# Decoder layer on eight cores: layernorm moved one stage later, its casts on GpSimd, the softmax reciprocal on ScalarE

## The diff under test

The mixer's layernorm of unit u-2 becomes a fourth stream of loop unit u; before, the layernorm of unit u-1 ended the third one. Both casts of a layernorm in the mixer and in attention are issued on GpSimd (`pool`); the two FFNs keep theirs on VectorE. In attention the layernorm of a group is split into two of 256 tokens and becomes a stream of its own one group later, so that the last loop step runs one beside the last output projection. The softmax reciprocal on VectorE becomes exp(-ln(sum)) on ScalarE. A flat view of the scratch `zsq` makes its slice contiguous at 256 tokens.

```diff
-        def layernorm(t0, n, gcol, bcol):
+        zsq_flat = zsq.rearrange("p c t -> p (c t)")
+
+        def layernorm(t0, n, gcol, bcol, cast_eng="dve"):
+            zsq = zsq_flat[:, :KC * n].rearrange("p (c t) -> p c t", c=KC)
             tok = slice(t0, t0 + n)
...
-            P.op("dve", lambda e: e.tensor_copy(XT[:, :, tok], RT[:, :, tok]), reads=rk, writes=xk)
+            P.op(cast_eng, lambda e: e.tensor_copy(XT[:, :, tok], RT[:, :, tok]), reads=rk, writes=xk)
...
-            P.op("dve", lambda e: e.tensor_copy(XT[:, :, tok], RT[:, :, tok]), reads=rk, writes=xk)
+            P.op(cast_eng, lambda e: e.tensor_copy(XT[:, :, tok], RT[:, :, tok]), reads=rk, writes=xk)
...
-                if u < NUU - 1:
-                    layernorm(t0, U, gcol, bcol)
...
-            for u in range(NUU + 1):
+            for u in range(NUU + 2):
                 streams = []
...
-                if u >= 1:
+                if 1 <= u <= NUU:
                     streams.append(lambda u=u: [Cpool(u - 1, h) for h in H4] + [Dout(u - 1)])
+                if 2 <= u:
+                    if u - 2 == NUU - 1:
+                        break
+                    streams.append(lambda u=u: layernorm((u - 2) * U, U, gcol, bcol, cast_eng="pool"))
                 P.interleave(streams)
...
-            return lambda: layernorm((NUU - 1) * U, U, gcol, bcol)
+            return lambda: layernorm((NUU - 1) * U, U, gcol, bcol, cast_eng="pool")
...
+            HN = TG // 2 if TG >= 512 else TG
+
+            def lnq(tg):
+                for t0 in range(tg * TG, (tg + 1) * TG, HN):
+                    layernorm(t0, HN, gcol, bcol, cast_eng="pool")
...
-                    P.op("dve", lambda e, i=i: e.reciprocal(rec[i], psb[3][:, :TG]), reads=[("ps", 3)], writes=[("rec", i)])
+                    P.op("act", lambda e, i=i: e.activation(rec[i], psb[3][:, :TG], AF.Ln), reads=[("ps", 3)], writes=[("rec", i)])
+                    P.op("act", lambda e, i=i: e.activation(rec[i], rec[i], AF.Exp, scale=-1.0), reads=[("rec", i)], writes=[("rec", i)])
...
                     if tg >= 1:
                         Op(tg - 1)
-                        if tg < NTG:
-                            layernorm(tg * TG - TG, TG, gcol, bcol)
                     if tg + 1 < NTG:
                         Qp(tg + 1)
                 if tg >= 1 or tg + 1 < NTG:
                     streams.append(qo)
+                if tg >= 2:
+                    streams.append(lambda tg=tg: lnq(tg - 2))
                 P.interleave(streams)
-            return lambda: layernorm((NTG - 1) * TG, TG, gcol, bcol)
+            return lambda: lnq(NTG - 1)
```

## What the kernel has to compute

```python
def _layernorm(x, g, b):
    mu = mean(x); var = mean((x - mu)**2)
    return (x - mu) * rsqrt(var + LN_EPS) * g + b

h = _layernorm(ALPHA * h + 0.5 * _swiglu(h, w_ffn1_in, w_ffn1_out), ln1_g, ln1_b)
h = _layernorm(ALPHA * h + _parallel_mixer(h, w_mix_in, ...), ln2_g, ln2_b)   # HGRN2 heads + causal pooling
h = _layernorm(ALPHA * h + _memory_attention(h, mem, wq, wk, wv, wo), ln3_g, ln3_b)
h = _layernorm(ALPHA * h + 0.5 * _swiglu(h, w_ffn2_in, w_ffn2_out), ln4_g, ln4_b)

def _memory_attention(h, mem, wq, wk, wv, wo):       # 4 heads of 256
    s = einsum('bshd,bmhd->bhsm', h @ wq, mem @ wk) * (256 ** -0.5)
    p = softmax(s, axis=-1)
    return einsum('bhsm,bmhd->bshd', p, mem @ wv) @ wo
```

## Where the time went without the edit

| | before |
|---|---|
| time, median of 4 (lowest to highest) | 2080.25 us (2079.66 to 2083.27) |
| profiled execution: time / span of its slowest core | 2084.5 / 2082.6 us |
| busy: PE, DVE, ACT, POOL | 1585.4 (76%), 784.4 (38%), 626.0 (30%), 95.6 (5%) us |
| chain that ended last | PE 67%, DVE 12%, ACT 7%, issue 6%, DMA 5% |
| 922 to 997 us (one mixer unit of 75 us): PE, DVE, ACT, POOL busy | 43.14, 38.61, 36.13, 3.54 us, clock 0.80 |
| 1310 to 1400 us (attention, 90 us): PE, DVE, ACT busy | 61.40, 57.21, 21.94 us, clock 0.79 and 0.76 |

### Profiler output for the unedited kernel

How to read it: one execution, slowest core, us unless ns; L and a number is a source line. 1 busy time by engine, 2 the same in 40 slices (tenths; PEclk the granted TensorE clock), 3 DMA queues, 4 the chain that set the end, 5 groups by cost and what they waited for, 6 DMA issues and landing times.

```text
span 2082.6 us, 22272 instructions; the slowest of 8 cores (2067.8 to 2082.6 us)
## 1 busy us (share of the span) xinstructions
PE 1585.4 (76%) x7808; PEld 804.1 (39%) x7808; DVE 784.4 (38%) x1107; ACT 626.0 (30%) x1094; POOL 95.6 (5%) x172
## 2 busy tenths in 40 slices
PE   5999999999345565565564556776679999999974
PEld 3444444444123343343343332222234444444432
DVE  2222123231543545455454330566623211233234
ACT  2212013230344445445443321233313210323114
POOL 0000000000210000000000010000000000000000
PEclk9999999999666777677775677878789999999986
DMA  6555354343900000000000065000023435344323
GB/s 142 93 82 97 61 84 76 66 75 58 143 1 1 1 1 1 1 1 1 1 1 1 1 104 78 1 0 1 0 47 75 81 63 99 57 76 89 56 49 142
DMA packets 31837, 104.37 MB, mean 50 GB/s; under 512 B 2160, under 2 KB 17648, under 8 KB 26096
## 3 DMA queue, kind: packets, MB, share of 16 engines
q0 software_dynamic: 26688, 85.07, 24.7%
q1 hardware_dynamic: 5040, 17.87, 2.5%
HBM read 179.61 MB, written 8.39 MB: 90 GB/s over the span
## 4 chain that ended last, share of the span: by engine, by line
PE 67%; DVE 12%; ACT 7%; issue 6%; DMA 5%; another core or an unknown queue 1%; POOL 0%; DVEq 0%; ACTq 0%; POOLq 0%; SPq 0%
PE ps L334 65%; DVE arena L399 2%; ACT arena L406 2%; DVE arena L873 2%; DMA arena<-wv 1%; DVE arena L402 1%; DMA arena<-x 1%; DMA arena<-wmi 1%; DVE arena L379 1%; DVE arena L720 1%; DMA out<-arena 1%; PE ps L426 1%; DVE arena L593 1%; ACT arena L595 0%
## 5 line engine op out<-in xcount | busy, mean ns | idle before, releaser
L334 PE MATMUL ps<-arena 128*128 128x512 bf16 (+1 forms) x7024 | 1497.5, 379 | 316.5 <-DVE arena L725 55.5
L334 PEld LDWEIGHTS ps<-arena 128*128 128x128 bf16 x7024 | 730.2, 105 | 1063.3 <-issue 417.6
L476 DVE SCALAR_TENSOR_TENSOR arena<-arena,ps 128x512 bf16<-128x512 f32 x176 | 120.9, 687 | 452.3 <-PE ps L334 399.5
L474 ACT ACTIVATE arena<-ps 128x512 f32<-128x512 f32 x176 | 105.0, 597 | 582.7 <-PE ps L334 582.6
L494 DVE SCALAR_TENSOR_TENSOR arena<-arena,ps 128x512 f32<-128x512 f32 x64 | 44.0, 687 | 250.0 <-PE ps L334 250.0
L406 ACT ACTIVATE arena<-arena 128x512 f32<-128x512 f32 (+1 forms) x160 | 106.0, 716 | 96.1 <-DVE arena L402 86.0
L380 ACT ACTIVATE arena<-arena 128x4096 bf16<-128x4096 f32 (+1 forms) x20 | 58.6, 2931 | 172.0 <-DVE arena L494 145.1
L624 PE MATMUL ps<-arena 128*128 128x128 f32 x64 | 17.2, 362 | 78.4 <-ACT arena L615 55.1
L873 DVE RECIPROCAL arena<-ps 128x512 f32<-128x512 f32 x16 | 53.6, 3349 | 53.4 <-PE ps L334 53.4
L402 DVE TENSOR_TENSOR arena<-arena 128x4096 f32<-128x4096 f32 (+1 forms) x20 | 71.3, 3567 | 2.4 <-DVE arena L399 2.4
L399 DVE TENSOR_TENSOR arena<-arena 128x4096 f32<-128x4096 f32 (+1 forms) x20 | 71.2, 3561 | 0.0
(11 more groups left out here) (103 smaller groups left out, 851.6 us busy)
## 6 DMA issues: line engine op xcount, KB each, us to landing
arena<-wf_in POOLq DMA_DIRECT2D x44, 1024.0 KB, 9.6
arena<-wf_out POOLq DMA_DIRECT2D x32, 704.0 KB, 7.3
arena<-x SPq DMA_DIRECT2D x16, 512.0 KB, 4.4
out<-arena SPq DMA_DIRECT2D x16, 512.0 KB, 2.7
arena<-wmi POOLq DMA_DIRECT2D x5, 1024.0 KB, 22.7
arena<-wmo POOLq DMA_DIRECT2D x2, 1024.0 KB, 42.9
arena<-wk POOLq DMA_DIRECT2D x2, 1024.0 KB, 16.2
arena<-wv POOLq DMA_DIRECT2D x2, 1024.0 KB, 27.0
```

What stands on the lines that cost most here:

```text
L334: ins = e.matmul(out, l, r, start=(i == 0), stop=(i == n - 1))
L474: P.op("act", lambda e, i=i, gb=gb: e.activation(sg[i], psb[gb][:, :TG], AF.Silu), reads=[("ps", gb)], writes=[("sg", i)])
L476: P.op("dve", lambda e, i=i, ub=ub, j=j, tg=tg: e.scalar_tensor_tensor(H[:, j, tg * TG:(tg + 1) * TG], sg[i], 0.5, psb[ub][:, :TG], ALU.mu ...
```

## A guess before measuring

It took the mixer to be bound by chains of short operations between engines, and attention by VectorE reciprocals. 20 us gained in the mixer, 4 lost at attention's entry and 27 gained in attention made 43: 2037 us, range 2006 to 2067.

## Measured

The edit saved 1.9% of the run time.

| | before | after |
|---|---|---|
| time, median (lowest to highest) | 2081.50 us (2079.66 to 2085.38, 8 runs; two more took 2118.02 and 2261.41) | 2043.63 us (2039.46 to 2045.23, 7 runs) |
| ratio to before | | 0.9814, 95% interval 0.9802 to 0.9825 |
| core 5, span and clock | 2067.8 us, 0.858 | 2037.4 us, 0.861 |
| core 5, 1265 to 1526 / 1249 to 1483 us: PE, DVE, ACT, POOL busy | 179.99, 140.64, 70.80, 1.75 us | 172.13, 74.22, 96.29, 25.36 us |

The kernel became 39 us faster (1.9%); 43 us were forecast (2.1%). Some executions are slower as a whole (the two extra ones of the table, and the profiled one after, where one die has a lower granted clock and a longer span), so times and ratios leave them out, and traces are read on core 5, which lies on the other die, unless all cores are named.

The account below looks back on a forecast made before the run.

Parts of the forecast that it names:

- Reciprocals, 35 us: In attention, two ScalarE passes of some 0.60 us replace each 3.36 us VectorE reciprocal: 2.2 us less for each of 16.
- The mixer, 20 us: Deferring the layernorm takes 63 us out of the mixer's units and pays 42 us back at later units' starts.
- 8 minus 6: Per mixer unit: 8 us fall away with the layernorm deferred; about 6 us return where it delays a later unit's chains.
- 15 for the one that loses a layernorm: In the mixer's seventh unit, which has no projections, deferring the layernorm removes about 15 us.
- Pool's casts, expected to hide behind the norm: Layernorm casts on Pool, 4 to 6 us each, are hidden behind the norm except at the entry of attention.
- The exposed layernorm, 8 us: At the end of attention, the deferred layernorm is exposed beside the last output projection for about 8 us.
- the 27 forecast: Attention's net gain in us: 35 from the reciprocals, less about 8 for the exposed layernorm.
- The entry of attention, 4 us lost: At the entry of attention, a Pool cast goes ahead of weight loads, costing 4 us.
- The way to be slower: Seven mixer units pay 12 us, a slow Pool cast stalls TensorE, attention gains only 10: about 2090 us; slower 0.08.

## Review

### Why the sum held while two of its terms missed

The prediction was 2037 us as 20 us gained in the mixer, 4 lost at the entry of attention, and 27 gained in attention: 35 from the reciprocals less 8 for an exposed layernorm. Measured were 2043.63 us, within its range of 2006 to 2067 us. The gain of 1.9% stays just short of 2%: if anything within 2% counts as the same time, that is the outcome to which the prediction gave 0.05.

**The main causes** of the 39 us are two: the reciprocal moved from VectorE to ScalarE, and the mixer's layernorm deferred with its casts on Pool. The reciprocal alone made the kernel 31.7 us faster (2082.6 to 2050.9 us), the mixer's part alone 21.9 us (2082.6 to 2060.7 us), and both together 55.0 us (2082.5 to 2027.5 us). What the change does to attention's layernorm takes some 16 us of that back (ratio to the kernel before 0.9737 without it, 0.9814 with it).

**Reciprocals, 35 us: about right, 31.7 measured, and 33.2 on top of the mixer's part.** They did pace the heads: 3.36 us each, started every 4.65 to 4.67 us on the path that ended last, and 20.1 us from the end of the saturated matmuls to the next long run. With two ScalarE passes of 0.59 and 0.62 us this stretch is 9.9 us, and VectorE's busy time in attention fell from 140.6 to 74.2 us with all parts of the change, and to 88.5 us with the reciprocal alone. TensorE then sets more of the pace, as forecast: busy 172 of 234 us, before 180 of 261 us.

**The mixer, 20 us: the size was right, its parts only in part.** It was 24.2 us in the traces of core 5, 23.1 us averaged over the eight cores, and 21.9 us by time. The first unit of the loop that had a layernorm before and has none now went from 73.0 to 64.9 us, 8.1 us where 8 were estimated for each. The next five, which gain one layernorm and lose one, went from 76.4 to 75.1 us each: 1.3 us net, where 8 minus 6 were estimated. The last two, which hold few or no projections, gave 9.6 us together, where the estimate had 15 for the one that loses a layernorm less 6 for each of the two that gain one, 3 us. So 3.5 us too many in the middle and 6.6 too few at the end nearly cancel.

**Pool's casts, expected to hide behind the norm: true in the mixer, and worth far more than that.** The prediction put a Pool cast at 4 to 6 us (it took 1.89 us) and took its engine for a side matter. With the mixer's casts put back on VectorE the kernel was 20.4 us slower (2025.1 to 2045.5 us) and over the eight cores the mixer took 555.8 us on average instead of 538.9; in the kernel before it was 560.8. So of the mixer's gain deferring with casts on VectorE makes some 5 us, and the move of the casts to Pool, which is busy for 3.3 us of a unit of 78.5 without them, some 17. Whether Pool casts would gain as much with the layernorm in its old place was not run. A VectorE cast is only 1.22 us long, but the first of each unit lies on the chain that ended last: it stands in the in-order queue behind the norm's operations and starts 14.1 us after the norm's first matmul, and the next scan operation and the statistics matmuls come after it. On Pool it starts 1.7 us before that matmul. A unit is 3.4 us longer with the casts on VectorE: 2.3 us by the end of the statistics, and 1.1 us later, in 40 matmuls that take 7.41 us instead of 6.29, which stays unexplained. How much of the 2.3 us is the cast's length and how much its late place is not shown.

**The exposed layernorm, 8 us: the step that failed.** The prediction saw it beside the last output projection and no further. There it was about right: the projection took 22.9 us (1426.94 to 1449.85) instead of 16.3. But from its end to the second FFN it was 11.2 us before and 33.1 us after, 21.9 us more. Two things stand in that stretch in a row: the second half of the deferred layernorm, which starts on TensorE only at 1454.05, and the first w_in load, which cannot be issued until that layernorm's last write, as the FFN's new phase waits for every operation emitted before. On top of this the second FFN lost 14.6 us that the prediction did not have at all, 12.0 of them in one wait. Its tail is now two layernorms of 20 operations, dealt one to six with the FFN's first pass, which has 187: 40 times 6 is 240, so the tail outlasts the pass (20 times 6 did not), and its last Pool cast stands ahead of the first w_out load in Pool's queue. TensorE waits for that load:

```profile
PE ps L334 <- DMA arena<-wf_in: 25.3, 1, 25.3
PE ps L334 <- DMA arena<-wf_out: 12.0, 1, 12.0
PE ps L334 <- POOL arena L382: 4.2, 1, 4.2
PE ps L334 <- DVE arena L903: 2.8, 1, 2.8
```

(who waited for whom on TensorE in the kernel after, 1440 to 1660 us: total us, times, longest). With attention's casts alone back on VectorE the hole in the FFN was gone (483.2 to 469.2 us), the exit was 29.0 us, and the kernel took 2025.1 us, 18.5 us less than the kernel after. So in attention the casts on Pool are a loss, by the queue that they share with the weight loads, and in the mixer, where no loads are issued, a gain of nearly the same size.

**What hid the miss.** The deferral also shortened attention itself by 15 to 17 us (217.5 us with the reciprocal alone and 215.3 with the mixer's part too, 200.1 after), which was not in the sum either. Attention with its exit gave 26.1 us (259.3 to 233.2), nearly the 27 forecast, from terms of -48.0 and +21.9 instead of -35 and +8. That the two cancel is luck. The 14.6 us in the FFN were then the one part left uncovered. With casts on VectorE the deferral in attention is a draw: 696.3 us for attention, exit and FFN, against 697.4 us in the old order.

**The entry of attention, 4 us lost:** 2.5 us in the pair of traces, but the same stretch spread from 57.4 to 60.7 us among the kernels with a Pool cast ahead of the loads and from 58.2 to 60.2 us among those without, so this term is not shown.

**The way to be slower**, each mixer unit paying 12 us instead of 6 and a slow Pool cast stalling TensorE, did not come: the Pool cast was 1.89 us. The kernel with all casts on VectorE had units of 78.5 us, longer than the 76.4 us of before, so this price was close where the casts stayed. The prediction gave about 2090 us for this way; its own terms (63 less 84 in the mixer, 4 lost at the entry, 10 gained in attention) make 2095.

### What to carry to other kernels

Judge a moved operation by the place that it takes in its new queue, and by what stands behind it there: the same cast on Pool gained 20 us where little stood in Pool's queue and lost 18 us where weight loads followed it. When work is deferred by a stage, follow it to the last stage, count the operations of the tail against those of the work that should cover it, and see what the next phase's first load waits for. A sum that comes out right does not vouch for its terms; two stretches of the trace, one on each side of the boundary, would have shown that they cancel. Read the end of a stretch from the engine's own rows: the chain that ended last left TensorE with three of the eight groups of a projection still to come, and cutting there moves some 10 us from one term to the other.

### What the runs showed of the hardware

A large Pool cast stopped VectorE operations with two SBUF inputs for about its own length. In the timeline of the kernel after, the 256-column multiply L619 took 2.17 us beside the 1.88 us cast; its median is 0.424 us, and with all casts on VectorE the longest of 25 was 0.426 us. A multiply with one input in PSUM was not touched, as here beside another cast (two of them, 0.65 us each):

```profile
1425.14 1.89 POOL L413 CAST arena<-arena 128x2048 bf16<-128x2048 f32 x1 [17.54 <-ACT arena L409]
...
1425.51 1.29 DVE L891 TENSOR_TENSOR arena<-ps,arena 128x512 bf16<-128x512 f32 x2 [3.15 <-ACT arena L885]
```

The Trainium skill, on the page "GPSIMD Engine Reference", section "1. Specifications", says that Pool's SBUF interfaces are shared with VectorE, with contention against VectorE instructions that have two SBUF inputs or run in a two-port mode. These rows agree for two SBUF inputs. I expected from this that Pool's casts would save VectorE nothing; VectorE's busy time indeed did not fall (119.6 us in 225 us), and yet the kernel gained. Why the stop itself costs so little was not tested; in the unit shown it falls on an operation just ahead of the norm, and the norm's first matmuls do not read its result.

The reciprocal was 3.35 us for 128x512, where other VectorE passes of that shape took 0.69 us. The Trainium skill, on the page "VectorE: DVE Perf Modes", section "First, the fixed hardware budget", describes it as an iterative divide with a repeat count of 8. The trace agrees in that it is several times slower than a plain pass.
